# Hand-over loads in the order of first use, value turns moved back, and the first two value tiles loaded in 512-byte rows

## The chip, the cores and the metric

One Trainium2 chip, all 8 NeuronCores, one program. Core c computes output rows 128c to 128c+127 and, on its own, everything of the sequence before them that these rows need. The metric is the device time of the slowest core in microseconds.

## What is computed

One hybrid decoder layer over 1024 tokens of width 1024 behind 16 meta tokens (T = 1040). Cut to what matters here:

```python
h = rms_norm(x, norm_w)
qa, ka, va, za, qi, ki, wi, qb, kb, vb, zb, bb, ab, ga, gb = split_columns(h @ w_in)
ya = (sparse_attention(qa, ka, va, qi, ki, wi, rel_bias) * silu(za)) @ w_proj_a
q, k, v = causal_depthwise_conv_silu(qb, kb, vb)             # kernel width 4
k = l2_norm(k); beta = sigmoid(bb); g = -exp(a_log) * softplus(ab + dt_bias)
# per chunk: (I + A) u = v * beta ; v_new = u - w S ; S = S * g_last + k_dec^T v_new
yb = (rms_norm(gated_delta_rule(q, k, v, g, beta)) * silu(zb)) @ w_proj_b
out = x + (sigmoid(ga) * ya + sigmoid(gb) * yb) @ w_out
```

Only the values v of the delta rule and their way into the kernel's second half are touched.

## The kernel before

**Two halves.** The first half (`normed_tokens`, `projections`) multiplies the normed tokens by `w_in`, feature by feature, in three float32r products (L88 to L90), and TensorE is busy with it without a break until about 406 us. The convolved keys and values go to DRAM feature-major (`y_dram[0]` keys, `y_dram[1]` values, 8 heads x 128 channels x 1152 tokens), attention keys and values to `ka_dram` and `va_dram` (4 pieces of 128 x 1040 each), the decay matrices to `U_dram`, the inverted 32x32 diagonal blocks to `X_dram`. The second half (`branches`) reads them back, in 9 tiles of 128 tokens for the delta rule, and runs the sparse attention of the core's own 128 queries in between. The stretch from about 380 to 450 us is the hand-over.

**Order of the work.** All engines walk one written plan (`branches_plan`, L1036 to L1086), each doing the items that it has a handler for, in plan order. An iteration t of the delta rule holds: `vt` t (VectorE turns and scales the value tile), `turn_x` (VectorE transposes the inverse blocks into W), `kt` t (TensorE turns the keys, 8 transposes at L1344, ScalarE scales them at L1769), `KS` t-1 (L1428; VectorE makes the right sides at L1607), `Y5`, `VN` t-1 (L1441; ScalarE L1776), `Z`, `ZT`, `SKV` t-1 (L1448; VectorE keeps the state at L1618), `Y6`, `W6`. Between these groups stand the items of a second list, the attention's: `own` 0 to 3 (the last four projections of the core's own tokens, 16 matmuls each at L97), `vtr` f,g (the attention values turned by TensorE, L1495, kept by VectorE, L1666 and L1668), `q_norm`, `row`, `qT`, `ksq`, `ksum`, `kexp`, `band`, `knorm`, `logit` (L1506, read by VectorE at L1701), `exp`, `turnp`, `mix`.

**Banks.** Items that write PSUM outside the scan's own banks are jobs; job n uses bank n % 5, and TensorE starts it only when job n-5 has been read (`job`, L1312; `JOBS_BY_ACT` and `JOBS_BY_DVE` say which engine reads).

**Loads.** SyncE issues nearly all loads in one written order and waits in line for what each needs. `first_loads` and `early_loads` (L1205, L1210) stand in the first half: tile 0; then the store of the inverse, `own_raw` 18, tile 1, U 1, inverse tiles 0 and 1, `own_raw` 19, attention values 0 and 1, tables and small vectors. `on_sync` (L1231) waits until the first half has filled its last bank (`wait_projected`), then: values 2, keys 0 and 1, `own_raw` 20 (L451, after `own` 0 is made), values 3, keys 2 and 3, `load_level` 2 (U and X), `own_raw` 21, the bias row's store, tile 2, eight loads of `band_rev`, then level t and tile t for t from 3 to 8. The rings U, X, yv, vt have 2 slots, yk and W have 3.

**A value tile.** `load_tokens` (L1182) loads tile t: the values in four DMAs at L1187 that place 32x32 blocks so that VectorE's blockwise transpose (`values`, L1569, instructions at L1577 and L1583) gives the tile with tokens on partitions; each contiguous piece is 32 floats, 128 bytes. The keys come in one DMA at L1189 with rows of 128 floats, 512 bytes.

```python
for i in range(P // BLK):
    r, cols = slice(BLK * i, BLK * i + BLK), slice(P * t + BLK * i, P * t + BLK * i + BLK)
    sp.dma_start(yv[r, s].rearrange("r h (d c) -> r (h d) c", c=BLK),
                 dram["y"][1, :, :, cols].rearrange("h (d r) c -> r (h d) c", r=BLK)).then_inc(yv_in[s], 16)
sp.dma_start(yk[:, t % KEYS], dram["y"][0, :, :, c].rearrange("h p i -> p h i")).then_inc(yk_in[s], 16)
```

Of the kernel before, what the change touches and what calls it, by code (L numbers as in the profile page):

```python
# [8 lines left out]
P = 128  # L9
# [18 lines left out]
BLK = 32  # L28
# [998 lines left out]
LAST = NT - 1  # L1027
# [11 lines left out]
def branches_plan():  # L1039
# [3 lines left out]
    for t in range(NT + 1):  # L1043
        now, before = t < NT, t - 1
        if t == NT // 2:
            delta += [[("gate_queries",)]]
        both = lambda what, when, n: [(what, n, g) for g in range(2)] if when else []
        delta += [([("vt", t)] if now else []) + ([("turn_x", t + (t > 1))] if 0 < t < LAST else []) + both("kt", now, t),
                  ([("own_queries",)] if before == SUMMED else []) + both("KS", before >= 1, before) + both("QS", before == LAST, LAST)]
        ahead = t + 1 if 1 <= t < LAST else None  # L1050
        if t == 1:
            delta += [both("Y5", True, 1), both("VN", True, 0), [("Z", 1)] + both("ZT", True, 1), both("SKV", True, 0),
                      [("Y6", 1)], [("turn_x", 2)] + both("Y5", True, 2)]
        else:
            delta += [both("Y5", ahead, ahead), both("VN", before >= 0, before) + both("at", t == LAST, LAST)]
        delta += [[("Z", ahead)] + both("ZT", True, ahead) if ahead else []]
        if t != 1:
            delta += [both("SKV", 0 <= before < LAST, before)]
        delta += [([("Y6", ahead)] if ahead else []) + ([("W6", t)] if now and t else [])]
# [31 lines left out]
JOBS_BY_ACT = ("own", "qs", "kt", "Y6", "W6", "QS", "ksum", "turnp", "gturn", "oT")  # L1091
JOBS_BY_DVE = ("row", "vtr", "qT", "Y5", "Z", "ZT", "at", "logit", "band", "ya")


def branches(nc, keep, place, banks, saves, consts, decay, own_decay, yq, hidden, qa, gdn_norm_w, rel_bias, table, q_norm_w, k_norm_w, dram, gT, oT, last_w, weights, h_own):
# [55 lines left out]
    def wait_filled(eng, job):  # L1151
        eng.wait_ge(filled, no[job] + 1)
# [28 lines left out]

    def load_tokens(sp, t):  # L1182

        s, c = t % RING, slice(P * t, P * t + P)
        for i in range(P // BLK):
            r, cols = slice(BLK * i, BLK * i + BLK), slice(P * t + BLK * i, P * t + BLK * i + BLK)
            sp.dma_start(yv[r, s].rearrange("r h (d c) -> r (h d) c", c=BLK),  # L1187
                         dram["y"][1, :, :, cols].rearrange("h (d r) c -> r (h d) c", r=BLK)).then_inc(yv_in[s], 16)
        sp.dma_start(yk[:, t % KEYS], dram["y"][0, :, :, c].rearrange("h p i -> p h i")).then_inc(yk_in[s], 16)  # L1189

# [14 lines left out]
    def first_loads(sp):  # L1205

        saves.wait_y(sp)
        load_tokens(sp, 0)

    def early_loads(sp, save_inverse, load_own):  # L1210

        save_inverse(sp)
        load_own(saves.plan.in_slots)
        load_tokens(sp, 1)
        load_factors(sp, 1)
        load_inverse(sp, 0)
# [13 lines left out]

    def on_sync(sp):  # L1231
        def load(t):
# [3 lines left out]
            sp.wait_ge(v_turned, t - RING + 1)  # L1236
            load_tokens(sp, t)

# [75 lines left out]
    def on_tensor(pe):  # L1314
# [116 lines left out]
        def solve(t, g):  # L1431
# [3 lines left out]
            else:  # L1435
                saves.wait_read(pe, projected[BANKS + 1 + g])
                pe.wait_ge(x_turned, 1)
                pe.wait_ge(v_scaled, 2)
            for h in group(g):
# [100 lines left out]
        def project_mixed(c):  # L1540
# [5 lines left out]

        walk({"own": late_own, "ya": project_mixed, "own_queries": own_queries, "kt": turn_tiles("kt", yk, KEYS),
              "at": by_queries, "QS": queries_by_state, "KS": keys_by_state, "VN": solve, "SKV": add_to_state,
# [4 lines left out]
    def on_vector(dve):  # L1553
# [4 lines left out]
        def turn_x(t):  # L1558
# [5 lines left out]
            if t >= TURNED:  # L1564
                dve.wait_ge(vn_made, 2 * (t - TURNED + 1))
            nc.vector.transpose(W[t % TURNED].rearrange("p h i -> p (h i)"),
                                X[:, s].rearrange("p h i -> p (h i)")).then_inc(x_turned, 1)

        def values(t):  # L1569

            s = t % RING
            dve.wait_ge(yv_in[s], 64 * (t // RING + 1))
            if t == 0:
                saves.wait_projected(dve)
# [4 lines left out]
            dve.wait_ge(v_turned, t + 1)  # L1579
            for g in range(2):  # L1580
                at = vt[:, s, 4 * g:4 * g + 4]
                scale = norm_k[:, t, 4 * g:4 * g + 4].unsqueeze(2).to_broadcast([P, 4, P])
                nc.vector.tensor_tensor(at, at, scale, ALU.mult).then_inc(v_scaled, 1)  # L1583

# [18 lines left out]
        def right_sides(t, g):  # L1603
            dve.wait_ge(ks_made, step_no(t - 1, g))
            dve.wait_ge(v_scaled, step_no(t, g))
            for h in group(g):
# [118 lines left out]
        def gate_a(c):  # L1725
# [4 lines left out]

        walk({"ya": gate_a, "own_queries": own_queries, "turn_x": turn_x, "vt": values, "at": own_decays, "KS": right_sides,
              "SKV": keep_state, "outputs": outputs, "out_norm": out_norm, "row": bias_row, "vtr": keep_values, "q_norm": q_norm,
# [389 lines left out]
```

## Time and profile before

| | us |
|---|---|
| median of the 2 runs shown (627.85 and 648.79) | 638.32 |
| the profiled execution, device time | 627.65 |
| its span on the slowest core (core 4), first to last instruction | 625.9 |
| spans of all cores | 620.5 to 625.9 |

The profile describes the execution of 627.65 us on its slowest core; 1.75 us lie outside the span. The two runs behind the median differ by 21 us, and the profiled execution agrees with the lower of them. Times below count from the start of core 4's span unless another core is named.

### The profile page before, as it was taken

The numbers are of one execution on the slowest core, as the hardware profiler recorded it, in microseconds if no ns is written. First come the engines' busy times: TensorE is split into PE (matmuls) and PEld (weight loads), VectorE is DVE, ScalarE is ACT, GpSimd is POOL, SyncE is SP. The second block draws the span as 40 slices with busy tenths as digits, with TensorE's granted clock in tenths as the row PEclk, the third lists the DMA queues.
The fourth block names the chain that finished last, engine by engine and source line by source line (L and its number), as shares of the span: only waits on it lengthen the run. The fifth ranks groups of instructions, "written<-read, shape, count | busy, mean of one in ns | idle before, by whom it ended". The sixth has DMA issues, their size and how long they took to land.

```text
span 625.9 us, 11132 instructions; the slowest of 8 cores (620.5 to 625.9 us)
## 1 busy us (share of the span) xinstructions
PE 586.1 (94%) x4399; PEld 526.9 (84%) x4399; DVE 454.5 (73%) x711; ACT 293.2 (47%) x627; POOL 157.0 (25%) x113
## 2 busy tenths in 40 slices
PE   3699999999999999999999999976997999998997
PEld 2598899999999999999999999964775878798643
DVE  3922468988985899988999999654549787766510
ACT  6636544666866741123222431143564496475600
POOL 1872218433432222223333334000005000000000
PEclk9999999999999999999999999987998699999999
DMA  8955049557869655973563649798697254753930
GB/s 194 302 124 150 3 96 292 149 128 198 250 133 294 142 154 114 204 203 91 148 169 80 190 149 250 161 287 236 136 188 150 57 114 81 172 190 120 317 134 34
DMA packets 153863, 103.03 MB, mean 165 GB/s; under 512 B 62308, under 2 KB 142396, under 8 KB 153740
## 3 DMA queue, kind: packets, MB, share of 16 engines
q1 hardware_dynamic: 136548, 82.04, 52.9%
q10 hardware_dynamic: 17264, 20.29, 9.5%
q8 instruction: 35, 0.57, 0.4%
q14 instruction: 16, 0.13, 0.1%
HBM read 80.04 MB, written 22.00 MB: 163 GB/s over the span
## 4 chain that ended last, share of the span: by engine, by line
PE 83%; DMA 5%; DVE 4%; ACT 3%; issue 2%; SPq 1%; POOL 1%; ACTq 0%; DVEq 0%
PE bank L88 15%; PE bank L90 15%; PE bank L89 15%; PE bank L97 13%; PE bank L1964 4%; PE bank L1441 3%; PE bank L709 3%; DMA own_raw<-in_w_in 2%; PE bank L1448 2%; PE bank L1428 2%; DMA xt<-in_x_hist 1%; DMA ka_dram<-stage 1%; PE bank L695 1%; PE bank L1488 1%; PE bank L1528 1%
## 5 line engine op out<-in xcount | busy, mean ns | idle before, releaser
L88 PE MATMUL bank<-h_high,w_high 128*128 128x352 f32 (+3 forms) x600 | 196.4, 327 | 0.0
L90 PE MATMUL bank<-h_high,w_low 128*128 128x352 f32 (+3 forms) x600 | 192.7, 321 | 0.0
L89 PE MATMUL bank<-h_low,w_high 128*128 128x352 f32 (+3 forms) x600 | 192.5, 321 | 0.0
L88 PEld LDWEIGHTS bank<-h_high,w_high 128*128 128x128 f32 (+1 forms) x600 | 112.4, 187 | 1.5 <-ACT early_free L764 1.0
L89 PEld LDWEIGHTS bank<-h_low,w_high 128*128 128x128 f32 (+1 forms) x600 | 112.5, 187 | 0.4
L90 PEld LDWEIGHTS bank<-h_high,w_low 128*128 128x128 f32 (+1 forms) x600 | 112.3, 187 | 0.2
L925 DVE SCALAR_TENSOR_TENSOR early_free<-early_free,cw 128x1040 f32<-128x1040 f32 x48 | 85.1, 1772 | 12.6 <-ACT early_free L802 11.4
L764 ACT ACTIVATE early_free<-bank 128x352 f32<-128x352 f32 (+3 forms) x77 | 32.3, 449 | 113.2 <-PE bank L90 102.4
L602 POOL CAST w_high<-w_raw 128x1024 fp32r<-128x1024 f32 x24 | 26.6, 1110 | 172.9 <-PE bank L90 167.3
L97 PE MATMUL bank<-own_raw,h_own 128*128 128x256 f32 x256 | 61.1, 394 | 5.1 <-DMA own_raw<-in_w_in 5.1
L604 POOL TENSOR_TENSOR w_low<-w_raw,w_high 128x1024 fp32r<-128x1024 f32 x24 | 62.3, 2596 | 2.0
L97 PEld LDWEIGHTS bank<-own_raw,h_own 128*128 128x128 f32 x256 | 50.2, 199 | 12.2 <-issue 5.3
L764 ACT ACTIVATE stage<-bank 128x352 f32<-128x352 f32 (+2 forms) x34 | 14.9, 437 | 58.8 <-PE bank L90 49.8
L903 DVE MAX8 top<-score 128x8 f32<-128x1040 f32 x32 | 39.7, 1241 | 0.7
L905 DVE MATCH_REPLACE8 score<-top,score 128x1040 f32<-128x1040 f32 x32 | 39.2, 1226 | 0.0
L1303 POOL MEMSET branch_space<- 128x1024 f32 x7 | 6.7, 953 | 121.7 <-PE bank L1389 69.7
L971 DVE TENSOR_TENSOR early_free<-early_free 72x124 f32<-72x124 f32 (+15 forms) x31 | 32.6, 1050 | 1.1
L969 DVE TENSOR_TENSOR early_free<-early_free 72x124 f32<-72x124 f32 (+15 forms) x31 | 31.0, 1000 | 0.8
L1776 ACT ACTIVATE branch_space<-bank,out_weight 128x128 f32<-128x128 f32 x72 | 19.7, 386 | 21.8 <-PE bank L1441 21.8
L1964 PE MATMUL bank<-branch_space 128*128 128x512 f32 x64 | 28.0, 593 | 0.5 <-ACT branch_space L1810 0.5
L206 POOL TENSOR_TENSOR h_low<-h,h_high 128x512 fp32r<-128x512 f32 (+1 forms) x18 | 23.6, 1341 | 16.2 <-ACT h_high L242 16.2
L1964 PEld LDWEIGHTS bank<-branch_space 128*128 128x128 f32 x64 | 11.9, 190 | 14.6 <-issue 14.6
(235 smaller groups left out, 954.8 us busy)
## 6 DMA issues: line engine op xcount, KB each, us to landing
own_raw<-in_w_in SPq DMA_DIRECT2D x22, 1024.0 KB, 11.6
w_raw<-in_w_in SPq DMA_DIRECT2D x24, 512.0 KB, 8.6
y_dram<-early_free ACTq DMA_DIRECT2D x16, 576.0 KB, 4.6
early_free<-grow_dram SPq DMA_DIRECT2D x8, 576.0 KB, 7.6
U_dram<-early_free ACTq DMA_DIRECT2D x8, 576.0 KB, 6.3
branch_space<-y_dram SPq DMA_DIRECT2D x36, 128.0 KB, 4.5
branch_space<-y_dram SPq DMA_DIRECT2D x9, 512.0 KB, 6.3
xt<-in_x_hist SPq DMA_DIRECT2D x8, 512.0 KB, 7.9
```

Source lines behind the costliest of these rows:

```text
L88: nc.tensor.matmul(out, w_high, x_high, start=(k == 0), stop=False)
L89: nc.tensor.matmul(out, w_high, x_low, start=False, stop=False)
L90: last = nc.tensor.matmul(out, w_low, x_high, start=False, stop=(k == len(ws) - 1))
L97: last = nc.tensor.matmul(out, w, x, start=(k == 0), stop=(k == len(ws) - 1))
L604: nc.gpsimd.tensor_tensor(low, raw_w, high, ALU.subtract).then_inc(w_low_ready, 1)
L764: nc.scalar.activation(dst, src, func).then_inc(read_act, 1)
L903: nc.vector.max(top8[:], score[:]).then_inc(step, 1)
L905: nc.vector.match_replace(score[:], top8[:], score[:], PICKED).then_inc(step, 1)
L925: nc.vector.scalar_tensor_tensor(dst, src, w, dst, ALU.mult, ALU.add).then_inc(conved, 1)
L969: nc.vector.tensor_tensor(product_of, factor, final, ALU.mult).then_inc(solved, 1)
L971: nc.vector.tensor_tensor(below, below, product_of, ALU.subtract).then_inc(solved, 1)
L1964: last = nc.tensor.matmul(out[:], ws[:, k], xs[:, k], start=(k == 0), stop=(k == KD - 1))
```

## The change

The loader of tiles is split into `load_keys` and `load_new` (values), and they are issued apart. The values of tiles 0 and 1 are loaded in one DMA each with rows of 128 floats, TensorE turns them (new job `vp`, 2 x 4 transposes a tile), and VectorE scales them out of PSUM. Tiles 2 to 8 are loaded and turned as before, but the turn `vt` t now stands after `SKV` t-1 (for the last tile after `VN` 7) and not at the iteration's start. SyncE's order is new throughout the hand-over.

```diff
 branches_plan:
-        delta += [([("vt", t)] if now else []) + ([("turn_x", t + (t > 1))] if 0 < t < LAST else []) + both("kt", now, t),
-                  ([("own_queries",)] if before == SUMMED else []) + both("KS", before >= 1, before) + both("QS", before == LAST, LAST)]
+        delta += [([("turn_x", t + (t > 1))] if 0 < t < LAST else []) + both("kt", now, t),
+                  ([("own_queries",)] if before == SUMMED else []) + both("KS", before >= 1, before) + both("QS", before == LAST, LAST)
+                  + both("vp", t == 1, 0)]
...
-                      [("Y6", 1)], [("turn_x", 2)] + both("Y5", True, 2)]
+                      both("vp", True, 1) + [("Y6", 1)], [("turn_x", 2)] + both("Y5", True, 2)]
-            delta += [both("Y5", ahead, ahead), both("VN", before >= 0, before) + both("at", t == LAST, LAST)]
+            delta += [both("Y5", ahead, ahead), both("VN", before >= 0, before) + ([("vt", LAST)] + both("at", True, LAST) if t == LAST else [])]
-            delta += [both("SKV", 0 <= before < LAST, before)]
+            delta += [both("SKV", 0 <= before < LAST, before) + ([("vt", t)] if 2 <= t < LAST else [])]
 loads:
+    def load_keys(sp, t):
+        sp.dma_start(yk[:, t % KEYS], dram["y"][0, :, :, P * t:P * t + P].rearrange("h p i -> p h i")).then_inc(yk_in[t % RING], 16)
+    def load_new(sp, t):
+        if t < RING:
+            sp.dma_start(yv[:, t], dram["y"][1, :, :, P * t:P * t + P].rearrange("h p i -> p h i")).then_inc(yv_in[t], 16)
+            return
...
 first_loads:
-        load_tokens(sp, 0)
+        load_keys(sp, 0)
+        load_values(sp, 0)
 early_loads:
         save_inverse(sp)
         load_own(saves.plan.in_slots)
-        load_tokens(sp, 1)
-        load_factors(sp, 1)
+        load_keys(sp, 1)
+        load_values(sp, 1)
         load_inverse(sp, 0)
         load_inverse(sp, 1)
         load_own(saves.plan.in_slots + 1)
-        load_values(sp, 0)
-        load_values(sp, 1)
+        load_factors(sp, 1)
+        load_new(sp, 0)
 on_sync:
+        def load_tile_new(t):
+            if t < 2 * RING:
+                wait_filled(sp, ("vp", t - RING, 1))
+            else:
+                sp.wait_ge(v_turned, t - 2 * RING + 1)
+            load_new(sp, t)
...
         saves.wait_projected(sp)
+        load_key(0)
         load_values(sp, 2)
-        load_key(0)
         load_key(1)
         load_late(2)
         load_values(sp, 3)
+        load_new(sp, 1)
         load_key(2)
+        load_level(2)
         load_key(3)
-        load_level(2)
         load_late(3)
+        load_tile_keys(2)
         read(sp, ("row",))
         sp.dma_start(dram["band"], row_sb[:]).then_inc(row_saved, 16)
-        load(2)
+        load_tile_new(2)
...
         for t in range(3, NT):
             load_level(t)
-            load(t)
+            load_tile_keys(t)
+            load_tile_new(t)
 on_tensor:
+        def turn_new(t, g):
+            out = job("vp", t, g)
+            pe.wait_ge(yv_in[t], 16)
+            for i, h in enumerate(group(g)):
+                last = nc.tensor.transpose(out[:, P * i:P * i + P], yv[:, t, h], ident)
+            last.then_inc(filled, 1)
 on_vector:
+        def first_values(t, g):
+            wait_filled(dve, ("vp", t, g))
+            nc.vector.tensor_tensor(vt[:, t, 4 * g:4 * g + 4], bank_of(("vp", t, g))[:].rearrange("p (h i) -> p h i", i=P),
+                                    scale_of(t, g), ALU.mult).then_inc(read_dve, 1)
```

`load_tile_keys` has the waits on `kt` and `KS` that the old loader had. `values`, `right_sides` and `solve` wait on the new counts.

## Rows read from the trace of the kernel before

**Rows 1.** Cores view: span and mean granted TensorE clock of the slowest core
```profile
core 4: 625.9 us, clock 0.977
```

**Rows 2.** The page: busy time of TensorE; DMA issues with KB and us to landing
```profile
PE 586.1 (94%) x4399; PEld 526.9 (84%) x4399; DVE 454.5 (73%) x711; ACT 293.2 (47%) x627; POOL 157.0 (25%) x113
...
own_raw<-in_w_in SPq DMA_DIRECT2D x22, 1024.0 KB, 11.6
```

**Rows 3.** Windows: length, busy PE PEld DVE ACT POOL, clock, DMA share, GB/s
```profile
396.00:446.00 50.00, 40.36 (x297) 34.67 (x296) 23.92 (x54) 18.77 (x43) 0.95 (x1) 0.90 0.88 233
```

**Rows 4.** Timeline of TensorE, hand-over: start, us, line; idle before and releaser
```profile
406.28 1.04 PE L1344 MATMUL bank<-consts,branch_space 128*128 128x128 f32 x8
407.16 3.62 PE L97 MATMUL bank<-own_raw,h_own 128*128 128x256 f32 x16
414.04 2.08 PE L1495 MATMUL bank<-consts,branch_space 128*16 128x128 f32 x9 [3.27 <-DMA branch_space<-va_dram]
415.92 4.02 PE L97 MATMUL bank<-own_raw,h_own 128*128 128x256 f32 x16
...
428.20 6.46 PE L97 MATMUL bank<-own_raw,h_own 128*128 128x256 f32 x16 [5.13 <-DMA own_raw<-in_w_in]
```

**Rows 5.** The same timeline on core 7
```profile
410.90 1.14 PE L1495 MATMUL bank<-consts,branch_space 128*16 128x128 f32 x9 [0.32 <-DMA branch_space<-va_dram]
...
425.67 6.24 PE L97 MATMUL bank<-own_raw,h_own 128*128 128x256 f32 x16 [5.15 <-DMA own_raw<-in_w_in]
```

**Rows 6.** Windows (columns of rows 3) of two stretches, core 4
```profile
428.00:432.00 4.00, 3.80 (x9) 3.11 (x10) 0.00 (x0) 0.00 (x0) 0.00 (x0) 0.50 0.88 250
...
486.00:488.00 2.00, 2.00 (x9) 1.58 (x8) 1.87 (x8) 0.00 (x0) 0.00 (x0) 0.50 0.26 71
```

**Rows 7.** Timeline of SyncE's queue: start, us of issuing, line, tile
```profile
380.69 13.00 SPq L1187 DMA_DIRECT2D branch_space<-y_dram  x4
...
396.06 6.30 SPq L1203 DMA_DIRECT2D branch_space<-X_dram  x8
402.40 0.45 SPq L451 DMA_DIRECT2D own_raw<-in_w_in  x1
...
412.60 0.42 SPq L451 DMA_DIRECT2D own_raw<-in_w_in  x1
```

**Rows 8.** DMA view of 402 to 406, then of 416 to 422 us
```profile
DMA packets 1917, 0.53 MB, mean 133 GB/s; under 512 B 1625, under 2 KB 1917, under 8 KB 1917
...
DMA packets 916, 1.68 MB, mean 280 GB/s; under 512 B 69, under 2 KB 657, under 8 KB 916
```

**Rows 9.** Timeline of VectorE
```profile
416.86 0.15 DVE L1656 TENSOR_SCALAR branch_space<-branch_space 128x1 f32<-128x1 f32 x1 [6.05 <-DMA branch_space<-in_k_norm_w]
...
477.40 1.24 DVE L1577 STREAM_TRANSPOSE branch_space<-branch_space 128x1024 f32<-128x1024 f32 x1
...
500.65 1.30 DVE L1583 TENSOR_TENSOR branch_space<-branch_space,norm_k 128x512 f32<-128x512 f32 x2
501.87 1.24 DVE L1566 STREAM_TRANSPOSE branch_space<-branch_space 128x1024 f32<-128x1024 f32 x1
...
512.18 0.57 DVE L1701 CUSTOM_DVE_ANT_0 branch_space<-bank,score 128x400 f32<-128x400 f32 x1
```

**Rows 10.** Timeline of ScalarE: an early output copied, the keys of tile 1 scaled
```profile
395.16 0.38 ACT L764 ACTIVATE stage<-bank 128x256 f32<-128x256 f32 x1 [3.00 <-PE bank L97]
...
421.90 2.17 ACT L1769 ACTIVATE branch_space<-bank,to_end 128x128 f32<-128x128 f32 x8 [1.49 <-PE bank L1344]
```

**Rows 11.** Timeline of TensorE, second to fourth iteration
```profile
482.22 1.07 PE L1416 MATMUL bank<-branch_space 32*32 32x32 f32 x32 [3.21 <-issue]
...
486.42 3.78 PE L1441 MATMUL bank<-branch_space 128*128 128x128 f32 x16
...
505.79 1.95 PE L1441 MATMUL bank<-branch_space 128*128 128x128 f32 x16
...
515.35 0.38 PE L1329 MATMUL bank<-consts,branch_space 128*128 128x1 f32 x2
```

More of the change, by code:

```diff
@@ L1091 @@
 JOBS_BY_ACT = ("own", "qs", "kt", "Y6", "W6", "QS", "ksum", "turnp", "gturn", "oT")
-JOBS_BY_DVE = ("row", "vtr", "qT", "Y5", "Z", "ZT", "at", "logit", "band", "ya")
+JOBS_BY_DVE = ("row", "vp", "vtr", "qT", "Y5", "Z", "ZT", "at", "logit", "band", "ya")
 def branches(nc, keep, place, banks, saves, consts, decay, own_decay, yq, hidden, qa, gdn_norm_w, rel_bias, table, q_norm_w, k_norm_w, dram, gT, oT, last_w, weights, h_own):
@@ L1180, in load_factors @@
         sp.dma_start(U[:, t % RING], dram["U"][t].rearrange("h j i -> j h i")).then_inc(u_in[t % RING], 16)
-    def load_tokens(sp, t):
-        s, c = t % RING, slice(P * t, P * t + P)
+    def load_keys(sp, t):
[4 more added lines that the diff above has]
+            return
         for i in range(P // BLK):
             r, cols = slice(BLK * i, BLK * i + BLK), slice(P * t + BLK * i, P * t + BLK * i + BLK)
-            sp.dma_start(yv[r, s].rearrange("r h (d c) -> r (h d) c", c=BLK),
-                         dram["y"][1, :, :, cols].rearrange("h (d r) c -> r (h d) c", r=BLK)).then_inc(yv_in[s], 16)
-        sp.dma_start(yk[:, t % KEYS], dram["y"][0, :, :, c].rearrange("h p i -> p h i")).then_inc(yk_in[s], 16)
+            sp.dma_start(yv[r, t % RING].rearrange("r h (d c) -> r (h d) c", c=BLK),
+                         dram["y"][1, :, :, cols].rearrange("h (d r) c -> r (h d) c", r=BLK)).then_inc(yv_in[t % RING], 16)
     def load_values(sp, f):
@@ L1231, in on_sync, with load_tile_keys @@
     def on_sync(sp):
-        def load(t):
+        def load_tile_keys(t):
             wait_filled(sp, ("kt", t - RING, 1))
@@ L1235, in load @@
                 sp.wait_ge(ks_made, step_no(t - KEYS - 1, 1))
-            sp.wait_ge(v_turned, t - RING + 1)
-            load_tokens(sp, t)
+            load_keys(sp, t)
+        def load_tile_new(t):
[4 more added lines that the diff above has]
+            load_new(sp, t)
         def load_level(t):
@@ L1437, in solve @@
                 pe.wait_ge(x_turned, 1)
-                pe.wait_ge(v_scaled, 2)
+                read(pe, ("vp", 0, 1))
             for h in group(g):
@@ L1545, in project_mixed @@
                           [last_w.wa[:, k, COLS[c]] for k in range(KA)]).then_inc(filled, 1)
-        walk({"own": late_own, "ya": project_mixed, "own_queries": own_queries, "kt": turn_tiles("kt", yk, KEYS),
+        walk({"own": late_own, "vp": turn_new, "ya": project_mixed, "own_queries": own_queries, "kt": turn_tiles("kt", yk, KEYS),
               "at": by_queries, "QS": queries_by_state, "KS": keys_by_state, "VN": solve, "SKV": add_to_state,
@@ L1567, in turn_x, with scale_of @@
                                 X[:, s].rearrange("p h i -> p (h i)")).then_inc(x_turned, 1)
+        def scale_of(t, g):
+            return norm_k[:, t, 4 * g:4 * g + 4].unsqueeze(2).to_broadcast([P, 4, P])
+        def first_values(t, g):
+            wait_filled(dve, ("vp", t, g))
+            nc.vector.tensor_tensor(vt[:, t, 4 * g:4 * g + 4], bank_of(("vp", t, g))[:].rearrange("p (h i) -> p h i", i=P),
+                                    scale_of(t, g), ALU.mult).then_inc(read_dve, 1)
         def values(t):
             s = t % RING
-            dve.wait_ge(yv_in[s], 64 * (t // RING + 1))
-            if t == 0:
-                saves.wait_projected(dve)
+            dve.wait_ge(yv_in[s], 16 + 64 * (t // RING))
             if t == RING:
@@ L1578, in values @@
                                 yv[:, s].rearrange("p h i -> p (h i)")).then_inc(v_turned, 1)
-            dve.wait_ge(v_turned, t + 1)
+            dve.wait_ge(v_turned, t - RING + 1)
             for g in range(2):
                 at = vt[:, s, 4 * g:4 * g + 4]
-                scale = norm_k[:, t, 4 * g:4 * g + 4].unsqueeze(2).to_broadcast([P, 4, P])
-                nc.vector.tensor_tensor(at, at, scale, ALU.mult).then_inc(v_scaled, 1)
+                nc.vector.tensor_tensor(at, at, scale_of(t, g), ALU.mult).then_inc(v_scaled, 1)
         def keep_y5(t, a):
@@ L1604, in right_sides @@
             dve.wait_ge(ks_made, step_no(t - 1, g))
-            dve.wait_ge(v_scaled, step_no(t, g))
+            if t < RING:
+                read(dve, ("vp", t, g))
+            else:
+                dve.wait_ge(v_scaled, step_no(t - RING, g))
             for h in group(g):
@@ L1729, in gate_a @@
                                     ALU.mult).then_inc(read_dve, 1)
-        walk({"ya": gate_a, "own_queries": own_queries, "turn_x": turn_x, "vt": values, "at": own_decays, "KS": right_sides,
+        walk({"ya": gate_a, "own_queries": own_queries, "turn_x": turn_x, "vt": values, "vp": first_values, "at": own_decays, "KS": right_sides,
               "SKV": keep_state, "outputs": outputs, "out_norm": out_norm, "row": bias_row, "vtr": keep_values, "q_norm": q_norm,
```

## The prediction

> **What bounds the kernel now.** I read the spans first: the slowest core has 625.9 us and a mean clock of 0.977 [rows 1]. The profiled execution took 627.65 us, so 1.75 us lie outside the span. TensorE is busy for 94% of it [rows 2]. By stages: until 406 us it never pauses; from 396 to 446 us it is busy for 40.4 of 50 us at a mean clock of 0.90 while the DMA engines are busy for 88% [rows 3]. So the hand-over is where a load can cost time.
>
> TensorE's timeline there [rows 4] shows the cost on core 4. The keys' turn of tile 0 starts at 406.28 and `own` 0 at 407.16 (3.62 us). Then TensorE stands 3.27 us for the attention values of piece 0. The nine transposes after it take 2.08 us, where the same line took 1.14 on core 7 [rows 5], and `own` 1 takes 4.02 where `own` 0 took 3.62. Then 5.13 us for `own_raw` 20, after which `own` 2 takes 6.46 for the same 16 matmuls: the granted clock was 0.50 there [rows 6], the lower level of 1.2 GHz after 5 us without work. The odd cores had their values in time (0.32 us on core 7) but stood just as long before `own` 2, which took 6.24 us from 425.67 [rows 5].
>
> Why the loads are late stands in SyncE's queue [rows 7]. The four DMAs with the values of tile 1 held the queue for 13.0 us, the eight with inverse blocks for 6.3, so `own_raw` 19 was issued only at 402.40 and the attention values behind it. `own_raw` 20 was issued at 412.60, though `own` 0 was made at 407.16 + 3.62 = 410.78, and landed 15.5 us later, against a median of 11.6 for such a load [rows 2]. What moves also matters: of 1917 packets at 402 to 406 us 1625 were under 512 B, at 133 GB/s; at 416 to 422 us 69 of 916, at 280 GB/s [rows 8].
>
> **The change part by part.**
>
> *Loads.* Tiles 0 and 1 lose 8 DMAs with 128-byte pieces (a tile is 4096 pieces) and get 2 of 1024 rows each. Attention values 0 move ahead of the inverse's store, values 1 to the place where the 13.0 us began at 380.69; the inverse blocks follow, and `own_raw` 19 can go at about 395, when `own_raw` 17 has been used (ScalarE copies its output at 395.16 [rows 10]). So the queue is free when the first half ends. From 406.4 on SyncE issues keys 0, values 2, keys 1 (three times 0.53 MB) and at about 410.9 `own_raw` 20 (1.05 MB). Those 2.65 MB at the 280 GB/s of [rows 8] take 9.5 us: landed at 416, with the stores and values 3 in between at 417 to 418. Bounds for this landing are 410.9 + 4 (its own bytes alone) = 415 and 410.9 + 15.5 = 426.4 (as late as before). I take 417.5, near the first, because the backlog ahead of it is gone.
>
> *TensorE until `own` 2.* `own` 0 ends at 410.8; nine transposes at full clock about 1.0, `own` 1 net 3.45 (the next work follows that much later), to 415.3. Then, as in the trace from 419.9, where `own` 1 ends (415.92 + 4.02), to 423.1, where the last wait begins (428.20 - 5.13): row, six `vtr` transposes, the keys of tile 1, three more and `qT`, 3.2 us; and new are the four and four transposes of `vp` 0. They cost what the keys' turn costs, 407.16 - 406.28 = 0.88 net. `own` 2 also needs the bank of the keys' second half, which ScalarE frees 2.17 us after it begins on them [rows 10]; they are filled from 417.2, so that ends at about 419.3. TensorE is done with `qT` at the same time. So `own` 2 starts at 419.4 and not at 428.20: 8.8 us. The load landed 1.9 us earlier. VectorE does not hold this up: it stood 6.05 us for a small vector until 416.86 [rows 9], issued after the slow loads; now that is issued near 400, and VectorE is ready by ScalarE's chain at 413.2.
>
> *`own` 2 itself* runs without 5 us of standing ahead of it: 3.62 for 6.46, 2.84 us. *`vp` 1* adds 0.88 later, in a stretch where TensorE is the bound, so it costs in full. Hand-over in sum: 8.8 + 2.84 - 0.88 = 10.8 us.
>
> On VectorE the two tiles lose a transpose of 1.24 us each [rows 9]; the scaling stays, reading PSUM. That is worth nothing here, since VectorE had slack: I bound it by 0 and 2.5 us and take 0. The Trainium skill (VectorE: DVE Perf Modes, Rules for kernel authors) says that for 32x32 transposes inside a bank VectorE's own is fastest, which speaks against `vp`. By the trace a tile costs VectorE 1.24 and TensorE 0.88 net; where TensorE is the bound the rule holds, and if nothing but the turn had changed it would give 1.76 us lost.
>
> *`vt` moved back.* Each iteration has the same 2.5 us on VectorE (1.24 and two scalings in 1.30 us [rows 9]), but they stand right after the state is kept and not before `turn_x`. In iterations 5 to 7 nothing stands between the two places, and the last one falls where VectorE waits for `VN` 7: 0. In iteration 2 the whole stretch up to 482.22 is VectorE's: `vt` 3 (from 477.40) and `turn_x` 4 delay the first logit's read, and TensorE stands 3.21 us for its bank [rows 9, 11]. Now `vt` 2 stands in the same stretch in its stead, so TensorE goes on at about 482 as before. In iterations 3 and 4 two pairs of logits come between: their reads move back by 2.5 us, and TensorE needs the first one's bank for the fourth logit. In iteration 4 that read was at 512.18 to 512.7 [rows 9] and is now at 515.3, while TensorE gets there at 513.4; the sums of the queries at 515.35 [rows 11] start after the other reads, at about 517.4, and everything behind hangs on them: 2.0 us lost (bounds 0 and 2.5). In iteration 3 ScalarE's long query activation sets the end anyway: 0.5 (same bounds).
>
> *SyncE's line.* The loads of tile t from 4 on now wait for `vt` t-2 in its later place, and U and X of t+1 stand behind them. The four value DMAs ahead of them are some 4 us of DMA time (0.52 MB at the 133 GB/s of [rows 8]), so U and X of tile 5 go out at about 483, and are needed at `turn_x` 5 at 501.87 [rows 9]: 0. If that cover were gone it would cost up to those 4 us an iteration.
>
> **Sum.** 627.65 - 10.8 + 2.5 = **619.4 us**, against the profiled execution; beside the median of 638.32, that stands for what an execution like the profiled one takes. The odd cores gain less (`own` 2 ended at 431.8 on core 7) but were 3 us ahead, so all cores end up close together and the slowest is near the same 619.
>
> **Rivals.**
>
> *A, the clock is spared too.* After the stop before 482.22 the clock stayed at 0.50 [rows 6]: `VN` took 3.78 us where 1.95 is usual [rows 11]; `SKV`, which follows with as many matmuls of the same shape, lost about the same, 3.6 us in sum. Now the 3.2 us split into some 2.3 (waiting for the bank of the second band, which VectorE reads after `vt` 2) and 0.8. For it: each stop is shorter. Against: their sum is the same within 10 us. And the 2.5 us of iterations 3 and 4 may be hidden. Both: 627.65 - 10.8 - 3.6 = 613.3; the second alone 616.9.
>
> *B, `own_raw` 20 is still late.* 3.2 MB of new order press on the same DMA engines. With the usual 11.6 us to landing [rows 2] it arrives at 422.5: `own` 2 starts 3.1 us later, 622.5, and with the lower clock 625.3. With 15.5 us, as if the 512-byte rows gave nothing and the change did not do what it says, 426.4: 8.8 shrinks to 1.8 and the 2.84 go, 627.65 - 1.8 + 0.88 + 2.5 = 629.2. Against it: nothing waits in the queue when it is issued.
>
> *C, slower: VectorE's turn starves the banks and the clock falls.* In iterations 3 and 4 TensorE newly stands 1.8 and 2.0 us before the fourth logit. If each brings the lower clock for as long as core 4 had it after 482 (about 13 us, so 6.5 us lost), the price is 2 x 6.5 + 3.8 = 16.8: 627.65 - 10.8 + 16.8 = 633.6. It outweighs the gain only if both fall so; one alone gives 625.9.
>
> **How the numbers follow.** Forecast 0.50, with its own range 616 to 623 (loops free to fully paid, plus the landing); A 0.20; B 0.20, of which 0.05 for the far end; C 0.10. From 613 (A with both) to 627 leaves out little more than B's far end and most of C. A measurement of this kernel tells about 2% from no change, 12.6 us. Faster by more needs 615.1 or less: most of A and the forecast's edge, 0.18. Slower by more needs over 640, beyond C as priced: 0.03. Within: 0.79.
>
> **What would show it.** In the changed profile `own_raw` 19 issued near 395, no wait of L1495 or L97 on a DMA between 406 and 425, `own` 2 starting at 419 to 420 and taking 3.6 us, clock 1.0 there; two groups of `vp` transposes of about 1 us; a stop of TensorE near 504 (iteration 4, shifted by 11 us) with the sums of queries after it. I am wrong if `own` 2 still waits on its load, if standing moves ahead of `VN` 0 (values 0 or U 1 late), if X of tile 5 or 6 is waited for, or if new stretches at half clock appear behind the logits.

## The result, and the profile after

The changed kernel takes 634.25 us (median of 27 executions), the kernel before 627.65 (median of 26). In some executions, whatever the kernel, the cores of one die (0 to 3, or 4 to 7) run at a lower clock; every ratio here leaves these out, and with them any execution more than 1.5% above its kernel's fastest. The ratio to the kernel before is 1.008, with a 95% interval of 1.0056 to 1.0103: slower by 0.8%, about 5 us, where 619.4 was forecast. The two medians, taken over all executions, give 1.011. The time lies above the range that was forecast, and within the 2% of no change. The profiled execution took 633.42 us. In it the cores no longer end together:

The cores view of the changed kernel (span, mean granted TensorE clock):

```profile
core 0: 627.5 us, clock 0.972
core 1: 631.7 us, clock 0.964
core 2: 623.0 us, clock 0.986
core 3: 617.9 us, clock 0.985
core 4: 625.0 us, clock 0.981
core 5: 623.5 us, clock 0.985
core 6: 627.3 us, clock 0.972
core 7: 629.9 us, clock 0.976
```

Core 3 is where the forecast put all of them (619.4 less the 1.75 us outside the span is 617.65), but in part by luck: it was already the shortest in the kernel before, with 620.5 us, and gained 2.6 and not 8. Core 1 is 13.8 us behind it; what follows is where they went. Line numbers have moved by 22 to 30: the keys' turn is L1366, `vtr` and row L1517, `KS` L1450, `VN` L1463, the logits L1528, their read L1731, the turn and scaling of the values L1605 and L1610.

**The hand-over.** SyncE's queue on core 1, for [rows 7]:

```profile
383.41 10.57 SPq L1208 DMA_DIRECT2D branch_space<-X_dram  x8
394.47 0.92 SPq L451 DMA_DIRECT2D own_raw<-in_w_in  x1
...
399.13 4.59 SPq L1228 DMA_DIRECT2D branch_space<-in_rel_bias  x1
...
408.17 0.44 SPq L1262 DMA_DIRECT2D branch_space<-ka_dram  x1
...
410.19 0.50 SPq L451 DMA_DIRECT2D own_raw<-in_w_in  x1
```

The 13.0 us of value loads are gone (the inverse's blocks hold the queue for 10.57 instead), `own_raw` 19 goes out at 394.47 where it went at 402.40, and `own_raw` 20 at 410.19, just as `own` 0 ends (406.54 + 3.62). As forecast, to a microsecond. TensorE's timeline on core 1, for [rows 4]:

```profile
406.54 3.62 PE L97 MATMUL bank<-own_raw,h_own 128*128 128x256 f32 x16
...
410.98 3.62 PE L97 MATMUL bank<-own_raw,h_own 128*128 128x256 f32 x16
...
418.00 0.60 PE L1503 MATMUL bank<-consts,branch_space 128*128 128x128 f32 x4
423.38 5.16 PE L97 MATMUL bank<-own_raw,h_own 128*128 128x256 f32 x16 [4.78 <-DMA own_raw<-in_w_in]
```

and on core 3:

```profile
418.34 3.70 PE L97 MATMUL bank<-own_raw,h_own 128*128 128x256 f32 x16 [0.20 <-ACT branch_space L1799]
```

The wait for the attention values is gone, and `own` 1 takes 3.62 us instead of 4.02. On core 3 `own` 2 starts at 418.34, a microsecond earlier than forecast, at full clock. On core 1 the same load lands only at 423.4, 13 us after its issue and 5 us after TensorE could have used it, and `own` 2 takes 5.16. The cores divide evenly: on 0, 3, 4 and 6 it was on time (start at 418.3 to 420.8), on 1, 2, 5 and 7 TensorE stood 4.0 to 4.8 us for it (start at 423.0 to 423.7).

What sets the late cores apart stands in SyncE's queue. The attention keys of piece 0 (L1262), the first load that waits for the end of the first half, went out at 408.17 on core 1 and at 408.1 to 408.7 on all four late cores, but at 405.4 to 406.6 on the four that were on time. On the late ones the loads ahead of it held the queue for longer (that of `in_rel_bias` for 4.3 to 5.4 us, and for 3.0 to 3.5 on the others), so the queue was not free at 406.4 as the forecast had it. `own_raw` 20 itself was issued at 409.7 to 410.9 on all eight, and landed 13.1 us later on core 1 and 8.5 us later on core 3.

The windows view of core 1, for [rows 3], and behind it the rest of the span (columns: start and end, length, busy PE PEld DVE ACT POOL, clock, DMA share, GB/s):

```profile
396.00:446.00 50.00, 43.03 (x406) 37.02 (x404) 23.98 (x55) 21.45 (x47) 1.92 (x2) 0.97 0.83 221
446.00:632.00 186.00, 172.15 (x1611) 128.35 (x1608) 105.42 (x275) 88.90 (x224) 11.26 (x13) 0.91 0.52 133
```

and the same rest on core 4 of the kernel before:

```profile
446.00:626.00 180.00, 166.59 (x1707) 124.74 (x1705) 109.12 (x280) 90.92 (x228) 13.16 (x14) 0.95 0.54 139
```

Even on the slowest core the hand-over is better than before (43.03 us busy for 40.4, clock 0.97 for 0.90). The loss is behind it, in a stretch where the clock is 0.91 and was 0.95.

**The iterations.** TensorE on core 1 from `VN` 1 on, for [rows 11]:

```profile
457.79 2.04 PE L1463 MATMUL bank<-branch_space 128*128 128x128 f32 x16
...
470.11 0.66 PE L1366 MATMUL bank<-consts,branch_space 128*128 128x128 f32 x4 [2.12 <-DVE branch_space L1715]
...
478.48 2.05 PE L1463 MATMUL bank<-branch_space 128*128 128x128 f32 x16
...
489.05 1.65 PE L1528 MATMUL bank<-branch_space,branch_rest 64*128 64x384 f32 x2 [2.71 <-DVE branch_rest L1731]
...
498.52 1.95 PE L1463 MATMUL bank<-branch_space 128*128 128x128 f32 x16
...
508.03 1.44 PE L1528 MATMUL bank<-branch_space,branch_rest 64*128 64x384 f32 x2 [1.54 <-DVE branch_rest L1731]
...
525.01 3.78 PE L1463 MATMUL bank<-branch_space 128*128 128x128 f32 x16
```

and on core 2:

```profile
498.99 1.95 PE L1463 MATMUL bank<-branch_space 128*128 128x128 f32 x16
...
508.50 0.91 PE L1528 MATMUL bank<-branch_space,branch_rest 64*128 64x384 f32 x2 [1.54 <-DVE branch_rest L1731]
...
519.62 2.16 PE L1463 MATMUL bank<-branch_space 128*128 128x128 f32 x16 [0.19 <-DVE branch_space L1637]
```

The stop of 3.21 us of iteration 2 has become 2.12, for the band's copy (L1715); two new stops stand before the fourth logit, 2.71 us in iteration 3 and 1.54 in iteration 4. What releases them is in VectorE's timeline on core 1: the read at 507.40 is queued behind the turn (1.24) and the scalings (1.29), in front of which the state is kept.

```profile
502.85 2.16 DVE L1648 SCALAR_TENSOR_TENSOR branch_space<-branch_space,whole,bank 128x128 f32<-128x128 f32 x8 [0.20 <-PE bank L1470]
504.92 1.24 DVE L1605 STREAM_TRANSPOSE branch_space<-branch_space 128x1024 f32<-128x1024 f32 x1
506.19 1.29 DVE L1610 TENSOR_TENSOR branch_space<-branch_space,norm_k 128x512 f32<-128x512 f32 x2
507.40 0.57 DVE L1731 CUSTOM_DVE_ANT_0 branch_space<-bank,score 128x400 f32<-128x400 f32 x1
```

Iteration 4, measured from `VN` 3 to `VN` 4, lasts 20.63 us on core 2 and 26.49 on core 1, after the same stop of 1.54 us (it is 1.54 or 1.55 on all eight cores). The windows view tells why; core 1, then core 3, whose iteration 4 lasted 20.60:

```profile
508.00:528.00 20.00, 19.97 (x128) 16.64 (x129) 7.18 (x24) 6.40 (x17) 0.00 (x0) 0.51 0.39 83
```

```profile
508.00:528.00 20.00, 19.81 (x260) 16.75 (x258) 12.59 (x38) 13.00 (x35) 0.95 (x1) 1.00 0.29 56
```

TensorE is busy for nearly the whole 20 us on both, but at the lower of its two levels (1.2 GHz) core 1 has 128 matmuls done where core 3 has 260. A busy share of 100% at half clock looks like the best row; only the clock column and the count give it away. After the stop of 1.54 us cores 2, 3 and 5 were at half clock for 3 to 4 us, cores 0, 1, 4, 6 and 7 for 17 to 21.

The eight spans sort by these two things alone. `own` 2 on time and short stretch: 617.9. Late and short: 623.0, 623.5. On time and long: 625.0, 627.3, 627.5. Late and long: 629.9, 631.7. By the means of these groups the late load costs 4.2 and 5.4 us, the long stretch 7.6 and 8.7. Two executions profiled are two samples only: in the second one (below) other cores were late and other ones long.

### The profile page after: what moved, and what is told of

It reads as the page before. It is cut to its first block, busy times and chain, and to the rows that moved or that the text cites. A ratio compares the mean times of both kernels' runs of the same rounds, so it can differ in the third digit from the quotient of the medians.

```text
span 631.7 us, 11157 instructions; the slowest of 8 cores (617.9 to 631.7 us)
## 1 busy us (share of the span) xinstructions
PE 594.0 (94%) x4415; PEld 532.8 (84%) x4415; DVE 452.2 (72%) x709; ACT 294.1 (47%) x627; POOL 156.3 (25%) x113
## 4 chain that ended last, share of the span: by engine, by line
PE 82%; DVE 7%; DMA 4%; ACT 2%; issue 2%; SPq 1%; POOL 1%; ACTq 0%; DVEq 0%
PE bank L88 15%; PE bank L90 15%; PE bank L89 15%; PE bank L97 13%; PE bank L1994 4%; PE bank L1463 3%; PE bank L709 3%; PE bank L1450 2%; DMA own_raw<-in_w_in 2%; PE bank L1550 2%; DVE branch_space L1648 2%; DMA xt<-in_x_hist 1%; PE bank L695 1%; PE bank L1528 1%; PE bank L1470 1%
## 5 line engine op out<-in xcount | busy, mean ns | idle before, releaser
L925 DVE SCALAR_TENSOR_TENSOR early_free<-early_free,cw 128x1040 f32<-128x1040 f32 x48 | 86.0, 1791 | 10.8 <-ACT early_free L802 9.7
L97 PE MATMUL bank<-own_raw,h_own 128*128 128x256 f32 x256 | 59.4, 386 | 4.8 <-DMA own_raw<-in_w_in 4.8
L97 PEld LDWEIGHTS bank<-own_raw,h_own 128*128 128x128 f32 x256 | 48.9, 194 | 11.4 <-issue 5.0
```

The source lines that it names most:

```text
L97: last = nc.tensor.matmul(out, w, x, start=(k == 0), stop=(k == len(ws) - 1))
L925: nc.vector.scalar_tensor_tensor(dst, src, w, dst, ALU.mult, ALU.add).then_inc(conved, 1)
```

## The experiments

Nine further kernels ran, and the change and one of the nine a second time, on three chips; the kernel before ran beside them on each (629.11, 629.26 and 629.44 us). Edits are to the changed kernel unless it is said otherwise. The plan's groups of an iteration are named as in the diff: its head, the group with `VN` t-1, the group with `SKV` t-1.

**Turns back at the head** (`vt` from tile 2 on at the iteration's start again; the loads as in the change).

```diff
-        delta += [([("turn_x", t + (t > 1))] ...
+        delta += [([("vt", t)] if now and t >= 2 else []) + ([("turn_x", t + (t > 1))] ...
-    both("VN", before >= 0, before) + ([("vt", LAST)] + both("at", True, LAST) if t == LAST else [])
+    both("VN", before >= 0, before) + both("at", t == LAST, LAST)
-    both("SKV", 0 <= before < LAST, before) + ([("vt", t)] if 2 <= t < LAST else [])
+    both("SKV", 0 <= before < LAST, before)
```

> The changed kernel with only the value turns of tiles 2 to 8 put back at the start of their iterations. Theory (the turn ahead of the logits' reads starves TensorE's banks in iterations 2 to 4, and the stops bring long stretches at the 0.50 clock): the stops before the fourth logit in iterations 3 and 4 vanish, the half-clock stretch after iteration 4's stop vanishes, and the kernel is 1.0 to 2.0% faster than the one before (ratio 0.980 to 0.990, some 615 to 621 us). Rival (the hand-over's new order and the TensorE turns cost what was lost): the ratio stays near the changed kernel's 1.008.

Measured: 0.9924 (0.9908 to 0.994), 1.6% faster than the change, and less of a gain than the 0.980 to 0.990 expected. The stops of 2.71 and 1.54 us are gone, and that of iteration 2 is back, core 5:

```profile
479.44 0.69 PE L1438 MATMUL bank<-branch_space 32*32 32x32 f32 x32 [3.21 <-issue]
```

So the loads alone are worth 0.8%, some 5 us; the move of `vt` gave that back and 5 us more.

**Turns moved in the kernel before** (the second half of the change alone; the loads as before).

```diff
-        delta += [([("vt", t)] if now else []) + ...
+        delta += [([("vt", t)] if t < 2 else []) + ...
```

and the groups of `VN` and `SKV` as in the change.

> The kernel before with only the plan move of the value turns of tiles 2 to 8; tiles 0 and 1, all loads' order and forms as before. Theory: the whole price of the moved turns and none of the hand-over's gain, ratio 1.015 to 1.03 (637 to 646 us), with stops of 1.5 to 3 us before the fourth logit of iterations 3 and 4 and half clock behind them. Rival (the moved turns are harmless): ratio 0.997 to 1.003.

Measured: 1.0026 (1.0007 to 1.0045), a sixth of the least loss expected: a miss. But this figure rests on two executions of thirteen. One of those left out, of 643.40 us, had core clocks of 0.962 to 0.983 on both dies and was left out for its time alone, and this time is what is looked for here. So take single dies, without those that have a core with a mean clock below 0.95. The longest core of a die then took 633.7 us (median of 16 dies), and 625.5 in the kernel before beside it (36 dies): 8 us more, 1.3%. From the first experiment to the change it is 621.1 (10 dies) to 631.0 (54 dies, on the chip of the first result), 10 us. Of the cores of these dies 18 of 64 had a mean clock of 0.973 or less, as 75 of 216 in the change, and 1 of 144 in the kernel before. The moved turns thus cost nearly as much on the old loads as on the new ones.

The profiled execution has the stops as the change has them; core 4, on the die with the normal clock:

```profile
498.26 1.95 PE L1441 MATMUL bank<-branch_space 128*128 128x128 f32 x16
...
507.77 0.91 PE L1506 MATMUL bank<-branch_space,branch_rest 64*128 64x384 f32 x2 [1.54 <-DVE branch_rest L1701]
...
518.91 2.16 PE L1441 MATMUL bank<-branch_space 128*128 128x128 f32 x16 [0.20 <-DVE branch_space L1607]
```

Iteration 4 lasts 20.65 us, as on core 2 of the change: the stop is there, and in this one execution the long stretch is on no core (half clock for 3 to 4 us in iteration 4 on seven of them). The stop is shown to come from the order, with either set of loads; that the low clocks of the other executions are the long stretch is inferred from their mean clocks, as no trace shows them.

**Turns in VectorE's own wait** (`vt` from tile 2 on behind `VN` t-1 and ahead of the read of the state).

```diff
-    both("VN", before >= 0, before) + ([("vt", LAST)] + both("at", True, LAST) if t == LAST else [])
+    both("VN", before >= 0, before) + ([("vt", t)] if 2 <= t <= LAST else []) + both("at", t == LAST, LAST)
-    both("SKV", 0 <= before < LAST, before) + ([("vt", t)] if 2 <= t < LAST else [])
+    both("SKV", 0 <= before < LAST, before)
```

> The changed kernel with the value turn t of every tile 2 to 8 placed behind VN t-1, where VectorE waited 1.3 to 3.6 us for TensorE in each iteration. Theory: VectorE's turn delays no logit's read, not even in iteration 2, so that TensorE's stop near 480 us shrinks from 3.2 us by up to 2.5; ratio 0.970 to 0.988, at least as fast as e1_turns_back. Rival (Z and ZT, which now stand behind the turn on VectorE, are on the path): 1 us lost in each of six iterations, ratio near 1.00.

Measured: 0.9826 (0.9775 to 0.9878), and once more on another chip:

> e3_turns_in_wait once more, on the chip of the other two, since its interval was wide: 0.978 to 0.988.

0.9817 (0.9773 to 0.9861). Core 3 of the second:

```profile
461.83 1.95 PE L1463 MATMUL bank<-branch_space 128*128 128x128 f32 x16
...
476.37 0.69 PE L1438 MATMUL bank<-branch_space 32*32 32x32 f32 x32 [0.29 <-issue]
...
480.57 3.78 PE L1463 MATMUL bank<-branch_space 128*128 128x128 f32 x16
...
499.95 1.95 PE L1463 MATMUL bank<-branch_space 128*128 128x128 f32 x16
...
516.58 2.16 PE L1463 MATMUL bank<-branch_space 128*128 128x128 f32 x16 [0.19 <-DVE branch_space L1637]
```

Iteration 4 is back at 16.63 us, what it was before, and iteration 2 has lost its old stop as well: 18.74 us from `VN` 1 to `VN` 2, where the kernel before had 21.66. Behind `VN` 4 another 2.7 us go (617.4 - 516.58 = 100.8 to the end, before 103.5), in iterations 5 and 7, which take 15.04 and 14.74 us where the kernel before had 16.07 and 16.24. In this place the same 2.5 us of VectorE's work delay nothing. What is left of the half clock (`VN` 2 in 3.78 us) follows a stop of 1.73 us before the second band's logit.

**Values in 128-byte pieces again** (the first experiment, with tiles 0 and 1 loaded and turned as before the change; the new order of the loads kept).

```diff
-                  + both("vp", t == 1, 0)]
+                  + ([("vt", 0)] if t == 1 else [])]
-        if t < RING:
-            sp.dma_start(yv[:, t], dram["y"][1, :, :, P * t:P * t + P].rearrange("h p i -> p h i")).then_inc(yv_in[t], 16)
-            return
...
```

> e1_turns_back with the values of tiles 0 and 1 again in 128-byte pieces turned by VectorE (the turns where the TensorE turns stood), the new order of the loads kept. If the 512-byte rows matter: own_raw 20 lands later by the 3 to 5 us that two tiles of 128-byte pieces need more, TensorE stands longer before own 2, and it is 0.3 to 1.0% slower than e1_turns_back. If only the order matters: the same as e1_turns_back within 0.3% or faster by TensorE's 1.8 us.

Measured: 0.9988 (0.9967 to 1.001), against 0.9924 with the rows of 512 bytes turned by TensorE: these are worth 0.6%, 4 us, together. The load was late on cores 1, 3, 5 and 7, where it was issued only at 414.0 to 415.6 (on the late cores of the first experiment at 411.0 to 412.0); core 3:

```profile
428.14 5.59 PE L97 MATMUL bank<-own_raw,h_own 128*128 128x256 f32 x16 [5.23 <-DMA own_raw<-in_w_in]
```

At 426 to 429 it starts as late as before the change [rows 4, 5]. So the new order of the loads without the shape gives next to nothing on the cores that decide. But the rows are not the only difference. VectorE has the turns of tiles 0 and 1 again, where `vp` stood, and from `VN` 0 to `VN` 1 this kernel takes 26.6 to 28.7 us, where six cores of the first experiment took 25.0: TensorE stands 1.84 us for a read of VectorE (L1610, at 452.39 on core 5) where it stood 0.95, and on six cores half clock follows. How the 4 us divide between the rows and VectorE's relief was not measured. By the price of the turns alone, 1.76 us as the prediction has it, this kernel should have been faster; it was 4 us slower. The Trainium skill (VectorE: DVE Perf Modes, Rules for kernel authors) calls VectorE's own transpose the fastest for 32x32 blocks within a bank. That may still hold for a turn alone, which no run timed; here the turn on TensorE is what lets the rows be loaded whole.

**The change once more.**

> The changed kernel itself, beside the next three on one chip. Expected as measured before: ratio 1.006 to 1.010. Cores that stop in iteration 4 ahead of the fourth logit show the 0.50 clock for 17 to 20 us and have spans 8 to 12 us longer than those that do not.

Measured: 1.0114 (1.0069 to 1.0159), a little above what was expected. `own` 2 was late on cores 1, 2, 5 and 6, the stretch long on 2, 4, 5 and 6. On time and short: 618.5, 619.9, 620.4; late and short: 625.4; on time and long: 622.6; late and long: 632.5, 633.3, 633.9.

**The fourth turn alone in the wait** (the change, with `vt` 4 moved from behind `SKV` 3 to behind `VN` 3).

```diff
-    ([("vt", LAST)] + both("at", True, LAST) if t == LAST else [])
+    ([("vt", t)] if t in (4, LAST) else []) + both("at", t == LAST, LAST)
-    ([("vt", t)] if 2 <= t < LAST else [])
+    ([("vt", t)] if 2 <= t < LAST and t != 4 else [])
```

> The changed kernel with the value turn of tile 4 alone placed behind VN 3; all the others as changed. Theory (the stop in iteration 4 and the long stretch at half clock behind it are most of the loss): the stop near 505 us and that stretch vanish on all cores, ratio 0.992 to 0.999, a gain of 6 to 10 us on a0_changed. Rival (the loss is spread over iterations 2 to 4 alike): a third of it, ratio near 1.003.

Measured: 0.9936 (0.9911 to 0.9961), against 1.0114 of the change on the same chip: 1.8%, 11 us, for the place of three instructions on VectorE. That is nearly all that moving every turn back gave (0.9924). Core 5, `VN` 3 and `VN` 4:

```profile
498.70 1.95 PE L1463 MATMUL bank<-branch_space 128*128 128x128 f32 x16
...
515.32 2.16 PE L1463 MATMUL bank<-branch_space 128*128 128x128 f32 x16 [0.18 <-DVE branch_space L1637]
```

and in the windows view of this core

```profile
500.00:528.00 28.00, 27.82 (x384) 23.28 (x383) 20.17 (x58) 21.88 (x57) 1.91 (x2) 1.00 0.41 85
```

Iteration 4 in 16.62 us, at full clock throughout.

**The fourth turn alone behind the state** (the mirror of it: all turns in the wait, `vt` 4 behind `SKV` 3).

```diff
-    ([("vt", t)] if 2 <= t <= LAST else [])
+    ([("vt", t)] if 2 <= t <= LAST and t != 4 else [])
-    both("SKV", 0 <= before < LAST, before)
+    both("SKV", 0 <= before < LAST, before) + ([("vt", t)] if t == 4 else [])
```

> e3_turns_in_wait with the turn of tile 4 alone put where the change has it, behind the state of iteration 4. Theory: that one place brings the stop of 1.5 to 2 us and, on most cores, the long half clock; 5 to 10 us slower than e3_turns_in_wait, ratio 0.990 to 0.998. Rival (only the sum of the moved turns matters): about 1.5 us slower, ratio 0.985.

Measured: 1.0004 (0.9972 to 1.0036), where 0.990 to 0.998 was expected: even dearer, 1.9% above the 0.982 of all turns in the wait. Core 2:

```profile
500.29 1.95 PE L1463 MATMUL bank<-branch_space 128*128 128x128 f32 x16
...
509.81 1.44 PE L1528 MATMUL bank<-branch_space,branch_rest 64*128 64x384 f32 x2 [1.54 <-DVE branch_rest L1731]
...
526.77 3.78 PE L1463 MATMUL bank<-branch_space 128*128 128x128 f32 x16
```

The stop of 1.54 us and the 26.48 us of iteration 4 are there again, without `vt` 3 and its stop in iteration 3. The long stretch was on cores 0, 2, 3 and 6. The two experiments together show the cause from both sides: `vt` 4 behind `SKV` 3 makes the stop, and what follows the stop costs up to 9.9 us.

**The load first** (turns in the wait, and `own_raw` 20 issued ahead of values 2 and keys 1).

```diff
-        load_key(1)
-        load_late(2)
...
+        load_late(2)
...
+        load_key(1)
```

> e3_turns_in_wait with own_raw 20 issued ahead of attention values 2 and keys 1 (1.06 MB less ahead of it). If the bytes queued ahead set its landing: it lands about 3 us earlier after its issue, the stops of 4 to 5 us ahead of own 2 on some cores shrink to under 2 us and their half clock goes; 1 to 4 us faster than e3_turns_in_wait, ratio 0.976 to 0.982. If the other core on the same memory sets it: no change.

Measured: 0.984 (0.9805 to 0.9874), no better than with the turns alone: a miss, as 0.976 to 0.982 was expected. `own` 2 was on time on all cores (start at 418.3 to 422.3, waits of 0.9 us at most), so the lateness goes when two loads fewer stand ahead. But core 6, and in smaller measure 7 and 0 (3.66 and 2.06 us), stood later for X of tile 3; TensorE and SyncE's queue on core 6:

```profile
457.65 1.06 PE L1438 MATMUL bank<-branch_space 32*32 32x32 f32 x32 [6.91 <-DMA branch_space<-X_dram]
```

```profile
443.02 5.51 SPq L1283 DMA_DIRECT2D branch_space<-band_dram  x8
...
449.22 4.86 SPq L1208 DMA_DIRECT2D branch_space<-X_dram  x4
```

**And X of tile 3 ahead of the band** (the same, with U and X of tile 3 issued before the eight reads of the band).

```diff
+        load_level(3)
...
         for t in range(3, NT):
-            load_level(t)
+            if t > 3:
+                load_level(t)
```

> e7_wait_own_first with U and X of tile 3 loaded ahead of the eight loads of band_rev. If X of tile 3, issued behind them, caused the stops of 2.1 to 6.9 us before Y5 3 on three cores: these vanish and the slowest core gains 2 to 5 us, ratio 0.976 to 0.982. If not: 0.984 as e7_wait_own_first, or band 0 waits for band_rev instead.

Measured: 0.9788 (0.9738 to 0.9839), the best of all; the wait for X is gone, core 5 has waits of 0.49, 1.21, 0.96, 0.29 and 1.73 us between 410 and 490. With the turns in the wait alone the ratio was 0.9817 on the same chip, and the intervals overlap: that the two loads' order adds something is likely and not shown.

**The kernel before with its turns in the wait** (none of the new loads).

> The kernel before with the value turns of tiles 2 to 8 behind VN t-1 and nothing else changed. If the place of the turn is worth something by itself (VectorE no longer holds the logits' reads in iteration 2, so TensorE's stop of 3.2 us near 480 and the half clock behind it go): ratio 0.985 to 0.993. If it only undoes a loss that the hand-over's change brings: 0.997 to 1.002.

Measured: 0.9892 (0.984 to 0.9944). Core 1:

```profile
428.63 6.55 PE L97 MATMUL bank<-own_raw,h_own 128*128 128x256 f32 x16 [5.18 <-DMA own_raw<-in_w_in]
...
479.92 0.69 PE L1416 MATMUL bank<-branch_space 32*32 32x32 f32 x32 [0.34 <-issue]
```

The hand-over waits as it did, the stop of iteration 2 is gone. The place of the turns is worth 1.1% by itself. The loads of the change give 0.7% on top of it (to 0.9817), with intervals that overlap; in the order of the last kernel they give 1.0% (to 0.9788), and those intervals just do not.

## Why the prediction was wrong, point by point

Two steps failed: `own_raw` 20 was taken to land at 417.5 on every core, and the stop in iteration 4 was priced at its own length, 2.0 us, where it cost 4.0 to 9.9.

The intervals between the `VN` of tiles 1 to 4 hold the whole of the iterations' part. Before, on core 4: 21.66, 19.37 and 16.63 us (`VN` 2 and 3 stand in [rows 11], `VN` 1 and 4 below). Changed, core 1: 20.69, 20.04, 26.49; core 2: 20.61, 20.60, 20.63. Turns in the wait, core 3: 18.74, 19.38, 16.63.

```profile
464.76 1.95 PE L1441 MATMUL bank<-branch_space 128*128 128x128 f32 x16
...
522.42 2.16 PE L1441 MATMUL bank<-branch_space 128*128 128x128 f32 x16 [0.19 <-DVE branch_space L1607]
```

- **Loads, issue times.** Right for the two `own_raw`: 394.47 for about 395, 410.19 for 410.9; the attention values came in time. Wrong on four cores for the loads between them, which were to start at 406.4 and started at 408.1 to 408.7.
- **The landing of `own_raw` 20.** This term failed on half of the cores. "I take 417.5" held on cores 0, 3, 4 and 6; on the others it was 423.0 to 423.7, inside the bounds of 415 to 426.4 and nearest to rival B's 422.5. On core 4, which the sum was made for, `VN` 1 starts at 453.75 and before at 464.76: 11.0 us for the hand-over's 10.8, right. On core 1 `VN` 0 (432.81) is only 6.1 us earlier than on core 4 before (438.95). As the slowest core sets the time, the loads were worth 0.8%, 5 us, and not 10.8, as the first experiment measured. The step's error was to reckon one core's 2.65 MB at a rate seen once, from a start at 406.4 that half of the cores missed, and to carry the result to eight.
- **`vp` for `vt`.** The kernel without it was 0.6% slower. TensorE's 0.88 us a tile was not measured by itself. Pricing VectorE's relief at nothing is doubtful: with the turns of tiles 0 and 1 on VectorE again, at this place, TensorE stood 0.9 us longer for it in the first iteration.
- **`vt` in iteration 2.** Right: the stop of 3.21 us went, 2.12 (2.3 in rival A) came in its place, with 0.5 us later on cores 1, 2, 3 and 5 and 1.7 on the others, and the iteration became 1.0 us shorter.
- **`vt` in iterations 3 and 4.** Here the prediction fell. The stops were foreseen at their place, 1.8 and 2.0 us long, and came as 2.71 and 1.54. Their price was not: "2.0 us lost (bounds 0 and 2.5)" was the time of the stop, and iteration 4 became longer by 4.0 us where the half clock was short and by 9.9 where it was long. The upper bound itself was false, since [rows 6] and [rows 11] already had the half clock behind a stop of 3.21 us. Behind `VN` 4 core 1 lost another 3.2 us to the end (631.7 - 525.01 = 106.7, before 625.9 - 522.42 = 103.5), and core 3 nothing (103.4).
- **In iteration 3** the forecast of 0.5 us was near against core 4, by whose rows it was made: 0.7 on core 1, 1.2 on core 2. Cores 0 to 3 and 6 had taken only 17.1 to 17.9 us for this iteration before, and lost 2.2 to 4.4.
- **Rivals.** C was the one that came true: its mechanism, its place and, at 633.6 for 633.42 of the profiled execution, its time. The sum agrees partly by luck, as it paid two long stretches and a full gain at the hand-over, where there were one long stretch, a shorter one of 7 us in iteration 3 and B's late load. It had a chance of 0.10 because "it outweighs the gain only if both fall so"; one was enough, with eight cores drawing and the slowest counting. A came in part: on core 1 the clock was 1.00 from 478 to 484 us, and `VN` 2 took 2.05 us for 3.78. But half clock now stood ahead of it (0.59 over 470 to 474), so that the iteration gained 1.0 us and not 3.6, and the stops of iterations 3 and 4 brought it back.

*What stays open.* Why a stop of 1.54 us is followed by 3 to 4 us at half clock on one core and by 17 to 21 on another, in the same execution; the experiments move the stop, not this choice. Why the small loads ahead hold SyncE's queue longer on one core of a pair is open too. That the late load is a matter of two cores sharing something is inferred from the pattern below; no kernel with one core's traffic alone was run.

## What to carry to other kernels

An engine's work in order has a price by what stands behind it in its queue: before moving 2.5 us of VectorE's work, ask which PSUM bank the next read frees, and put it where the engine waits for TensorE anyway (here behind `VN`: 1.1% for a line, without any new load). Where TensorE is the bound, price a stop on it as the stop plus the half clock that may follow (here 1.54 us became 4.0 to 9.9), and as the worst of all cores: a mechanism that each core meets with a chance of one half is the likely case for the slowest of eight. A load that is moved earlier should be looked for on every core, and the next load that it pushes back along with it.

## What the hardware did that was not expected

The same stop of 1.54 us on TensorE, after the same work, was followed by a granted clock of 1.00 over 508 to 528 us on core 3 and of 0.51 on core 1; the long stretch made 128 matmuls of 260. The long stretch thus costs 5.9 us more than the short one (26.49 - 20.63), after the same 1.54 us of standing.

The 1.05 MB of `own_raw` 20, issued at 410.19 on core 1, took 13 us there, while on core 3 it was there by 418.3. In the profiled execution of the change exactly one core of each pair (0 and 1, 2 and 3, 4 and 5, 6 and 7) was late, 1, 2, 5 and 7; in the second, 1, 2, 5 and 6; with the 128-byte pieces all the odd ones. Which of the two it is changes from one execution to the next. In both executions of the change it is in each pair the core that issued its attention keys 0 later: at 408.0 us or after, and on the others by 407.1.
